# A hybrid decoder step on one core: identity turns into unread PSUM banks taken out of five stages

## Chip, cores and metric

The kernel runs on one core of one Trainium2 chip, as one launch with one program. Times are device microseconds (us) of that core. Every figure of time below is from runs of the kernel before, or from one execution of it taken by the hardware profiler.

## What is computed

One step of a one-layer decoder for a prompt of 1024 tokens and a sample group of 8 x 8 tokens that share all weights. In the reference, shortened:

```python
x = _layernorm(ALPHA * x + 0.5 * _swiglu(x, ffa_w_gate, ffa_w_up, ffa_w_down), ln1_g, ln1_b)
proj = x @ w_in                       # 1024 x 2208: queries, latent, rotary key, RWKV columns
y_mla = latent attention over the prompt, or over 16 cached pages per sample row
y_rw  = RWKV-7 recurrence with low-rank decay, gate and bonus
x = _layernorm(ALPHA * x + concat(y_mla, y_rw) @ w_out, ln2_g, ln2_b)
x = _layernorm(ALPHA * x + 0.5 * _swiglu(x, ffb_w_gate, ffb_w_up, ffb_w_down), ln3_g, ln3_b)
```

Outputs are both activations, the new latent and rotary-key rows, the recurrence states and the shift buffers. All of it is float32, with products kept precise by splitting operands into a high and a low part (`split3`: three products in place of one). A turn of the identity, the subject here, adds nothing to any of these: it transposes the constant `S.ident` into a bank of PSUM that no engine reads.

## The kernel before

Each engine runs its own instruction list in written order and waits on semaphores; there is no planner, so the order in the code is the order of the work. The stages follow one another on each engine: `ffn` "a" (tiles `_a`, 0 to about 765 us of the span), `in_projection` (`_pj`), `mla_prompt` (`_mp`), `mla_sample` (`_ms`), `rwkv` (`_rk`), `out_projection` (`_wo`), and `ffn` "b" (`_b`). The helper that the change removes, `turn_ident` (L4011 to L4014), issues `count` transposes of the 128 x 128 identity on TensorE, without a wait and without a semaphore. Its ten calls:

- `ffn`, L830, called in both instances: 28 turns after the last of nine input tiles has been transposed (`turn(k)`, L730) and before the first product `up_slot(0, 0)` (L763). The product waits for the low parts that VectorE makes of the transposed tiles (L1022), and for the first weight slot. ScalarE makes the high parts (`copy`, L844), GpSimd some low parts (L1229). The third product waits for a snapshot of the first that ScalarE takes (`snapshot`), after it has filled seven weight slots.
- `in_projection`: L1591, 9 turns after each of the five tiles of block 1 (`turn`, L1495); and L1612, 22 turns in block 0, between `lora(0, 3)` and `norm2(0, 0)` (L1551). The tiles of a block go TensorE, ScalarE (`x_hi`, L1628), VectorE (L1799), over two pairs of banks: tile n+2 waits for VectorE's part of tile n. The first product of the block is L1507. Column steps (`c_step`, L1525) double-buffer their split weights: ScalarE makes the high part (L1637), VectorE the low one (L1806), and both engines also work on the results of earlier steps in a fixed order, in which `key_norm` (L1694, L1695) of a head pair makes what `norm2` of this pair waits for.
- `mla_sample`: L2646, L2655 and L2668, 3 turns after each transposed group of cache pages (`turn_pages`, L2584, 8 groups for each of the first two pairs of rows); L2647, 6 turns more after the fourth group; and L2661, 9 turns between the projection of the queries to the latent space (L2659) and the first scores (L2594, L2596). Groups of pages alternate between two banks, which ScalarE (even) and VectorE (odd) copy out; the same engines do rotary work, maxima and exponentials in between.
- `rwkv`: L3285 and L3287, 5 and 6 turns beside the last two small steps of the sample attention, while VectorE masks the first scores (L3480 to L3484).

For example, in `mla_sample`:

```python
            for k in range(4):
                turn_pages(0, range(k, k + 1))
                S.turn_ident(nc, unused, 3)
            S.turn_ident(nc, unused, 6)
            pe.wait_ge(q_roped.h, q_roped.at(1))
```

Of the kernel before, what the change touches and what calls it, by code (L numbers as in the profile page):

```python
# [24 lines left out]
P = 128  # L25
# [297 lines left out]
def ffn(nc, S, blk, tag, x_src, wg, wu, wd, g_dram, b_dram, dst, scratch, before, last_stage):  # L323
# [5 lines left out]
    with ExitStack() as ctx:  # L329
# [18 lines left out]
        ps = ctx.enter_context(nc.psum_tensor(f"ps_{tag}", [P, 8, 512], F32))  # L348
# [367 lines left out]
        def _(pe):  # L716
# [109 lines left out]
            for k in range(NT):  # L826
                if before is not None and k in (0, 2):
                    before.free(pe, k // 2)
                turn(k)
            S.turn_ident(nc, ps[:, 2, :P], 28)  # L830
            for u in range(UNITS):
                for i in range(7):
                    up_slot(u, i)
# [481 lines left out]
def in_projection(nc, S, blk, before, x_src, w_in, A, rope_tab, prep, pend, bon, lat, shift_out, ckv_out, krope_out, sems, late, first):  # L1315
# [4 lines left out]
    with ExitStack() as ctx:  # L1320
# [35 lines left out]
        ps = ctx.enter_context(nc.psum_tensor("ps_pj", [P, 8, 512], F32))  # L1356
# [127 lines left out]
        def _(pe):  # L1484
# [59 lines left out]
            def norm2(b, p):  # L1544
                pe.wait_ge(sq_made.h, sq_made.at(b * NPAIR + p + 1))
                if p == 0:
                    pe.wait_ge(av_made.h, av_made.at(b * NPAIR + NPAIR - 1 + b))
                else:
                    pe.wait_ge(n2_max.h, n2_max.at(b * NPAIR + p))
                for q, (o, c) in enumerate(PIECES[b]):  # L1550
                    last = nc.tensor.matmul(ps[:, 4 + q, :c], block[:], sq[:, o:o + c], start=True, stop=True)  # L1551
                last.then_inc(n2_done.h, 1)
# [24 lines left out]
            for b in range(2):  # L1577
                if b == 0:
                    before.summed(pe, None)
                    turn(0)  # L1580
                    turn(1)
                    before.by_tile(pe, 0)
                    turn(2)
                    before.by_tile(pe, 1)
                    turn(3)
                    before.by_tile(pe, 2)
                    before.by_tile(pe, 3)
                else:
                    for n in BLOCKS[1]:
                        turn(n)  # L1590
                        S.turn_ident(nc, ps[:, 5, :P], 9)  # L1591
                pe.wait_ge(xlo_made.h, xlo_made.at(4 + 5 * b))
                if b == 1:
                    pe.wait_ge(n2_max.h, n2_max.at(NPAIR))
                    pe.wait_ge(bon_made.h, bon_made.at(1))
                    pe.wait_ge(lat_made.h, lat_made.at(4))
                for j in range(4):
                    m_step(b, j)
                c_step(b, 4)
                c_step(b, 5)  # L1600
                lora(b, 0)
                for p in range(NPAIR):
                    for j in range(3):
                        i = 6 + 3 * p + j
                        c_step(b, i)
                        if p == 0:
                            if j < 2:
                                lora(b, j + 1)
                            else:
                                lora(b, 3)  # L1610
                                if b == 0:
                                    S.turn_ident(nc, ps[:, 1, :P], 22)  # L1612
                                norm2(b, 0)
                        elif j == 1:
                            norm2(b, p)
                            bonus(b, p - 1)
                        lt = {(1, 0): 0, (1, 2): 1, (2, 1): 2, (2, 2): 3, (3, 1): 4}.get((p, j))
                        if lt is not None and lt < len(BLOCKS[b]):
                            turn_lat(BLOCKS[b][lt])
                bonus(b, NPAIR - 1)  # L1620
# [892 lines left out]
def mla_sample(nc, S, blk, lat, I, y_mla, sems, before, finished, used, group0):  # L2513
# [3 lines left out]
    with ExitStack() as ctx:  # L2517
# [16 lines left out]
        ps = ctx.enter_context(nc.psum_tensor("ps_ms", [P, 8, 512], F32))  # L2534
# [40 lines left out]
        def _(pe):  # L2575
# [67 lines left out]
            unused = ps[:, 7, :P]  # L2643
            for k in range(4):
                turn_pages(0, range(k, k + 1))
                S.turn_ident(nc, unused, 3)  # L2646
            S.turn_ident(nc, unused, 6)  # L2647
            pe.wait_ge(q_roped.h, q_roped.at(1))
            for h in range(H):
                nc.tensor.transpose(ps[:HD, 2, h * TS:(h + 1) * TS], qs[:, h, :HD], S.ident[:TS, :TS])  # L2650
# [1 line left out]
            last.then_inc(qt_done.h, 1)  # L2652
            for k in range(4, 8):
                turn_pages(0, range(k, k + 1))
                S.turn_ident(nc, unused, 3)  # L2655
            pe.wait_ge(qn_made.h, qn_made.at(1))
            before.outputs_read(pe)
            for h in range(H):
                last = nc.tensor.matmul(ps[:, 6, h * TS:(h + 1) * TS], wukT[:, h, :], qnT[:, h, :], start=True, stop=True)  # L2659
            last.then_inc(ql_done.h, 1)  # L2660
            S.turn_ident(nc, unused, 9)  # L2661
            pe.wait_ge(new_in.h, new_in.at(64))
            pe.wait_ge(qr_made.h, qr_made.at(2))
            pe.wait_ge(ql_made.h, ql_made.at(1))
            scores(0)
            for k in range(8):
                turn_pages(1, range(k, k + 1))
                S.turn_ident(nc, unused, 3)  # L2668
            for p in range(NPR):
                turn_probs(p)  # L2670
                if p + 1 < NPR:
# [206 lines left out]
def rwkv(nc, S, blk, prep, pend, bon, state_wkv, A, y_rw, states_out, sems, before, finished, group0):  # L2878
# [3 lines left out]
    with ExitStack() as ctx:  # L2882
# [22 lines left out]
        ps = ctx.enter_context(nc.psum_tensor("ps_rk", [P, 8, 512], F32))  # L2905
# [41 lines left out]
        def prompt(g):  # L2947
            return g < NP
# [77 lines left out]
        def _(pe):  # L3026
# [243 lines left out]
            for i in range(NGR + 1):  # L3270
                a = i if i < NGR else None
                b = i - 1 if 0 <= i - 1 < NGR else None
# [9 lines left out]
                    scores(a)  # L3282
                if a == 0:
                    before.last_turn()
                    S.turn_ident(nc, ps[:, 2, :P], 5)  # L3285
                    before.last_values()
                    S.turn_ident(nc, ps[:, 2, :P], 6)  # L3287
                if b is not None and prompt(b):
                    power16(b)
                if c is not None:  # L3290
# [693 lines left out]
class Shared:  # L3984
# [23 lines left out]
        self.rms_eps = ctx.enter_context(nc.sbuf_tensor("rms_eps", [P, 1], F32))  # L4008
        self.gn_eps = ctx.enter_context(nc.sbuf_tensor("gn_eps", [P, 1], F32))

    def turn_ident(self, nc, unused, count):  # L4011

        for _ in range(count):
            nc.tensor.transpose(unused, self.ident[:], self.ident[:])  # L4014


def make_constants(nc, S, blk):

# [115 lines left out]
```

## Time and profile before

| what | us |
|---|---|
| runs before | 2457.91, 2441.76, 2458.9 |
| median of the three | 2457.91 |
| the profiled execution, its own time | 2459.68 |
| its span, first to last instruction | 2458.0 |
| TensorE busy in the span | 2371.1 |
| VectorE busy | 1567.6 |
| ScalarE busy | 1012.3 |
| GpSimd busy | 432.8 |

The span is that of the instructions; 1.68 us of the execution's own time lie around it. The mean granted TensorE clock over the span is 0.986 of full speed. PE is TensorE, PEld its weight loads, DVE VectorE, ACT ScalarE, POOL GpSimd, SP the engine that issues most transfers. In a timeline a row is: start, duration, engine, line, operation, tiles written and read, shape, count, and in brackets the idle time of the engine before it with what ended it.

### The profile page before, as it was taken

Reading aid. Unit: us, or ns where it says so; the run is one execution under the profiler, and the core shown is the slowest. Engines: PE = TensorE matmul, PEld = TensorE weight load, DVE = VectorE, ACT = ScalarE, POOL = GpSimd, SP = SyncE. Lnnn points to the kernel's source line nnn. Section 1 sums busy time; section 2 is a strip of 40 time slices with the busy share of each in tenths; the row PEclk is TensorE's granted clock in tenths of the full one; section 3 lists DMA queues with packets and bytes.
Section 4 is the critical chain, followed back from the end, with each engine's and each line's share of the span. In section 5 each row is a group of like instructions: output and inputs, shape, how many; then the busy total and the mean of one; then the engine's idle time right before and its main releaser. Section 6 shows DMA issues by size and latency. Waiting matters only on the chain.

```text
span 2458.0 us, 52723 instructions
## 1 busy us (share of the span) xinstructions
PE 2371.1 (96%) x21093; PEld 2101.3 (85%) x21093; DVE 1567.6 (64%) x2730; ACT 1012.3 (41%) x1786; POOL 432.8 (18%) x421
## 2 busy tenths in 40 slices
PE   8999999999999999999999999999799999999997
PEld 7999999988878799666657988877799999998886
DVE  6777766565685847677633444463777776666568
ACT  5333333354545646433333333342533333345343
POOL 4232100000042212000000122333522210000005
PEclk8999999999999999999999999999899999999999
DMA  4465523397554444422122022244355552339653
GB/s 159 163 204 173 199 82 113 113 316 231 177 186 134 136 114 118 134 58 61 33 70 101 28 73 66 72 164 138 128 197 195 175 187 83 110 129 316 214 174 116
DMA packets 306657, 346.59 MB, mean 141 GB/s; under 512 B 39633, under 2 KB 206370, under 8 KB 304882
## 3 DMA queue, kind: packets, MB, share of 16 engines
q1 hardware_dynamic: 252946, 286.85, 36.2%
q10 hardware_dynamic: 52256, 53.62, 6.2%
q8 instruction: 166, 2.72, 0.5%
q0 software_dynamic: 1216, 2.80, 0.4%
q14 instruction: 73, 0.60, 0.1%
HBM read 244.25 MB, written 98.41 MB: 139 GB/s over the span
## 4 chain that ended last, share of the span: by engine, by line
PE 83%; DVE 8%; issue 4%; ACT 3%; POOL 1%; DMA 1%; SPq 0%; ACTq 0%; POOLq 0%; DVEq 0%
PE ps_b L763 18%; PE ps_a L763 17%; PE ps_a L473 6%; PE ps_b L473 6%; PE ps_rk L3077 6%; PE ps_pj L1525 4%; PE ps_wo L3872 4%; PE ps_mp L2265 3%; PE ps_mp L2291 2%; PE ps_pj L1507 2%; PE ps_mp L2279 1%; PE ps_rk L3167 1%; PE ps_mp L2250 1%; DVE W_a L1061 1%; PE ps_rk L3073 1%
## 5 line engine op out<-in xcount | busy, mean ns | idle before, releaser
L763 PE MATMUL ps_b<-X_b,W_b 128*128 128x272 f32 x3696 | 466.3, 289 | 4.5 <-DVE X_b L1022 3.9
L763 PEld LDWEIGHTS ps_b<-X_b,W_b 128*128 128x128 f32 x3696 | 464.9, 189 | 5.9 <-DVE X_b L1022 4.1
L763 PE MATMUL ps_a<-X_a,W_a 128*128 128x272 f32 x3696 | 465.4, 288 | 4.5 <-DVE X_a L1022 1.7
L763 PEld LDWEIGHTS ps_a<-X_a,W_a 128*128 128x128 f32 x3696 | 463.5, 189 | 6.4 <-DVE G_a L1079 3.0
L473 PE MATMUL ps_a<-W_a,H_a 128*128 128x512 f32 x924 | 216.1, 390 | 0.0
L473 PE MATMUL ps_b<-W_b,H_b 128*128 128x512 f32 x924 | 214.8, 389 | 1.0 <-DVE H_b L1108 1.0
L473 PEld LDWEIGHTS ps_b<-W_b,H_b 128*128 128x128 f32 x924 | 173.3, 188 | 37.3 <-DVE W_b L1061 1.4
L473 PEld LDWEIGHTS ps_a<-W_a,H_a 128*128 128x128 f32 x924 | 173.8, 188 | 36.0
L844 ACT ACTIVATE W_a<-wraw_a 128x512 fp32r<-128x512 f32 x154 | 95.8, 629 | 163.7 <-PE ps_a L763 65.1
L844 ACT ACTIVATE W_b<-wraw_b 128x512 fp32r<-128x512 f32 x154 | 95.8, 629 | 162.7 <-PE ps_b L763 64.4
L1061 DVE TENSOR_TENSOR W_b<-wraw_b,W_b 128x512 fp32r<-128x512 f32 x154 | 113.7, 744 | 69.4 <-ACT W_b L844 69.4
L1061 DVE TENSOR_TENSOR W_a<-wraw_a,W_a 128x512 fp32r<-128x512 f32 x154 | 111.9, 732 | 69.2 <-ACT W_a L844 69.2
L1061 DVE TENSOR_TENSOR W_a<-T_a,W_a 128x512 fp32r<-128x512 f32 x88 | 73.6, 836 | 45.8 <-ACT W_a L844 45.7
L1061 DVE TENSOR_TENSOR W_b<-T_b,W_b 128x512 fp32r<-128x512 f32 x88 | 71.7, 814 | 45.1 <-ACT W_b L844 45.0
L1219 POOL TENSOR_TENSOR hraw_a<-hraw_a 128x512 f32<-128x512 f32 x44 | 68.0, 1545 | 182.5 <-DMA hraw_a<-in_ffa_w_down 179.9
L1219 POOL TENSOR_TENSOR hraw_b<-hraw_b 128x512 f32<-128x512 f32 x44 | 67.0, 1523 | 181.7 <-DMA hraw_b<-in_ffb_w_down 179.1
L1525 PE MATMUL ps_pj<-xhi_pj,whi_pj 128*128 128x288 f32 (+1 forms) x336 | 94.1, 334 | 0.0
L844 ACT ACTIVATE G_b<-ps_b 128x544 f32<-128x544 f32 x66 | 41.2, 624 | 122.5 <-PE ps_b L763 122.5
L1525 PE MATMUL ps_pj<-xhi_pj,wlo_pj 128*128 128x288 f32 (+1 forms) x336 | 91.6, 327 | 0.0
L1525 PE MATMUL ps_pj<-xlo_pj,whi_pj 128*128 128x288 f32 (+1 forms) x336 | 91.5, 327 | 0.0
L844 ACT ACTIVATE G_a<-ps_a 128x544 f32<-128x544 f32 x66 | 41.2, 625 | 121.2 <-PE ps_a L763 121.2
L844 ACT ACTIVATE W_a<-T_a 128x512 fp32r<-128x512 f32 x88 | 55.2, 628 | 83.0 <-PE ps_a L763 66.7
(495 smaller groups left out, 4290.7 us busy)
## 6 DMA issues: line engine op xcount, KB each, us to landing
hraw_a<-hidden SPq DMA_DIRECT2D x77, 256.0 KB, 3.6
hraw_b<-hidden SPq DMA_DIRECT2D x77, 256.0 KB, 3.7
wraw_pj<-in_w_in SPq DMA_DIRECT2D x28, 512.0 KB, 3.7
wraw_a<-in_ffa_w_gate SPq DMA_DIRECT2D x22, 512.0 KB, 4.7
wraw_a<-in_ffa_w_up SPq DMA_DIRECT2D x22, 512.0 KB, 4.9
hraw_a<-in_ffa_w_down SPq DMA_DIRECT2D x22, 512.0 KB, 5.4
down_sums<-hraw_a SPq DMA_DIRECT2D x11, 1024.0 KB, 6.5
wraw_a<-down_sums SPq DMA_DIRECT2D x44, 256.0 KB, 2.9
```

The source lines that it names most:

```text
L473: last = nc.tensor.matmul(ps[:, banks_of(i)[a], :], hidden(s, hp)[:, a * P:(a + 1) * P], W[:, n % WC, wp, :], start=(i != 2 and j == 0 and ...
L763: last = nc.tensor.matmul(ps[:, bank + p, :PIECE], W[:, n % WC, wp, k * P:(k + 1) * P], operand(i, xp)[:, k, p * PIECE:(p + 1) * PIECE], s ...
L844: return nc.scalar.activation(out, src, ACT.Copy)
L1061: V.tensor_tensor(W[:, n % WC, 1, :], source(n), W[:, n % WC, 0, :].bitcast(F32), ALU.subtract).then_inc(Q.w_split.h, 1)
L1219: G_.tensor_tensor(hraw[:, out, :512], hraw[:, a, :512], hraw[:, b, :512], ALU.subtract).then_inc(Q.d_made.h, 1)
L1507: last = nc.tensor.matmul(ps[:r, mla_bank(b, n), :MLA_COLS], x[:, 2 * j + kk, cols], w[:, s % 2, kk * MLA_COLS:(kk + 1) * MLA_COLS], start ...
L1525: last = nc.tensor.matmul(ps[:, bank, :c], w[:, s % 2, k * P:(k + 1) * P], x[:, k, o:o + c], start=(k == 0 and n == 0), stop=(k == KD - 1 ...
L2250: last = nc.tensor.matmul(ps[:, 7, :], wq[:, u, a, :], lat[:, a, c], start=(a == 0), stop=(a == 1))
L2265: last = nc.tensor.matmul(ps[:, 2 * (i % 2) + c // 512, :w], qT[:, u, i * P:(i + 1) * P], kT[:, u, c:c + w], start=True, stop=True)
L2291: last = nc.tensor.matmul(ps[:, 6, i * HD:(i + 1) * HD], PT[:, i % 2, j, :], v, start=(j == 0), stop=(j == i))
L3077: return mm(out[pair_rows(k)], lhsT[pair_rows(k)], rhs[pair_rows(k)], start=start, stop=stop, tile_position=(W * k, W * k), skip_group_che ...
L3872: last = nc.tensor.matmul(ps[:r, out_bank(t) + c, :], a[:, s, k, :r], b[:, k, c * 512:(c + 1) * 512], start=(k == 0 and n == 0), stop=(k = ...
```

## The change

All ten calls of `turn_ident` and the helper are removed. No wait, semaphore, tile, transfer or other instruction is changed. The kernel issues 197 transposes fewer on TensorE (28 in each of the two `ffn`, 67 in `in_projection`, 63 in `mla_sample`, 11 in `rwkv`), each with its weight load.

```diff
@@ ffn
                 turn(k)
-            S.turn_ident(nc, ps[:, 2, :P], 28)
             for u in range(UNITS):
@@ in_projection
                     for n in BLOCKS[1]:
                         turn(n)
-                        S.turn_ident(nc, ps[:, 5, :P], 9)
...
                                 lora(b, 3)
-                                if b == 0:
-                                    S.turn_ident(nc, ps[:, 1, :P], 22)
                                 norm2(b, 0)
@@ mla_sample
             for k in range(4):
                 turn_pages(0, range(k, k + 1))
-                S.turn_ident(nc, unused, 3)
-            S.turn_ident(nc, unused, 6)
...
             for k in range(4, 8):
                 turn_pages(0, range(k, k + 1))
-                S.turn_ident(nc, unused, 3)
...
             last.then_inc(ql_done.h, 1)
-            S.turn_ident(nc, unused, 9)
...
             for k in range(8):
                 turn_pages(1, range(k, k + 1))
-                S.turn_ident(nc, unused, 3)
@@ rwkv
                     before.last_turn()
-                    S.turn_ident(nc, ps[:, 2, :P], 5)
                     before.last_values()
-                    S.turn_ident(nc, ps[:, 2, :P], 6)
```

## Rows read from the trace of the kernel before

**Rows 1.** The page, part 1: busy time, share of the span, instructions.
```profile
PE 2371.1 (96%) x21093; PEld 2101.3 (85%) x21093; DVE 1567.6 (64%) x2730; ACT 1012.3 (41%) x1786; POOL 432.8 (18%) x421
```
**Rows 2.** Line L4014: duration ns min/median/max, first and last start in us.
```profile
L4014 PE MATMUL ps_pj<-ident x67: 272/273/421, 788.4 to 863.8; 128*128 128x128 f32 x67
...
L4014 PE MATMUL ps_ms<-ident x63: 272/273/327, 1224.3 to 1253.1; 128*128 128x128 f32 x63
...
L4014 PE MATMUL ps_a<-ident x28: 273/418/473, 23.9 to 28.7; 128*128 128x128 f32 x28
...
L4014 PE MATMUL ps_b<-ident x28: 272/273/473, 1738.7 to 1742.9; 128*128 128x128 f32 x28
...
L4014 PE MATMUL ps_rk<-ident x11: 272/273/327, 1320.5 to 1322.8; 128*128 128x128 f32 x11
```
**Rows 3.** Windows: start:end length, busy (x) PE PEld DVE ACT POOL, PEclk, DMA, GB/s.
```profile
1739.00:1741.00 2.00, 2.00 (x11) 2.00 (x11) 2.00 (x5) 1.48 (x4) 2.00 (x3) 0.50 0.02 4
1741.10:1743.00 1.90, 1.90 (x19) 1.80 (x17) 1.51 (x3) 1.33 (x3) 1.90 (x3) 1.00 0.00 0
1743.20:1747.00 3.80, 0.00 (x0) 0.00 (x0) 3.70 (x7) 1.35 (x7) 2.63 (x3) 1.00 0.00 0
1748.00:1751.00 3.00, 3.00 (x15) 3.00 (x14) 2.27 (x5) 1.76 (x4) 1.20 (x2) 0.50 0.00 0
1751.50:1754.50 3.00, 3.00 (x26) 3.00 (x25) 2.99 (x5) 2.22 (x5) 0.00 (x0) 1.00 0.02 5
```
**Rows 4.** Timeline, TensorE, from the turns of ffn "a" to its third product.
```profile
23.93 5.04 PE L4014 MATMUL ps_a<-ident 128*128 128x128 f32 x28
...
30.71 3.27 PE L763 MATMUL ps_a<-X_a,W_a 128*128 128x272 f32 x24 [1.74 <-DVE X_a L1022]
...
38.23 12.00 PE L763 MATMUL ps_a<-X_a,W_a 128*128 128x272 f32 x94 [0.82 <-issue]
```
**Rows 5.** Timeline, block 0 of the projection, around its 22 turns.
```profile
787.50 1.06 ACT L1637 ACTIVATE whi_pj<-wraw_pj 128x1024 fp32r<-128x1024 f32 x1 [3.46 <-PE ps_pj L1525]
...
788.39 2.62 PE L4014 MATMUL ps_pj<-ident 128*128 128x128 f32 x22
...
797.79 0.69 DVE L1928 TENSOR_TENSOR kkn_pj<-kkn_pj,rn_pj 128x512 f32<-128x512 f32 x1 [2.59 <-ACT rn_pj L1721]
...
802.88 0.71 ACT L1695 ACTIVATE sq_pj<-Kc_pj,vecs_pj 128x512 f32<-128x512 f32 x1
...
803.64 1.12 PE L1551 MATMUL ps_pj<-sq_pj,block_pj 128*128 128x512 f32 x2 [0.37 <-ACT sq_pj L1695]
```
**Rows 6.** Timeline, block 1 of the projection: a tile, its 9 turns, the first product.
```profile
852.98 1.35 PE L1495 MATMUL ps_pj<-ident,xin_pj 128*128 128x128 f32 x8 [2.67 <-ACT t_pj L1660]
...
859.26 1.15 PE L4014 MATMUL ps_pj<-ident 128*128 128x128 f32 x9
859.46 1.03 ACT L1628 ACTIVATE xhi_pj<-ps_pj 128x1024 fp32r<-128x1024 f32 x1 [0.83 <-PE ps_pj L1495]
...
860.52 1.23 DVE L1799 TENSOR_TENSOR xlo_pj<-ps_pj,xhi_pj 128x1024 fp32r<-128x1024 f32 x1 [0.63 <-ACT xhi_pj L1628]
...
864.31 0.46 PE L1507 MATMUL ps_pj<-whi_pj,xhi_pj 128*128 128x416 f32 x1 [0.28 <-DVE xlo_pj L1799]
```
**Rows 7.** Timeline, sample attention: a late bank, 9 turns, first scores, a late bank.
```profile
1227.11 0.63 PE L2584 MATMUL ps_ms<-ident,ck_si 128*128 128x128 f32 x4 [0.76 <-DVE ckT_ms L2694]
...
1227.57 1.15 PE L4014 MATMUL ps_ms<-ident 128*128 128x128 f32 x9
...
1236.48 1.12 PE L2594 MATMUL ps_ms<-kr_si,qr_ms 64*128 64x512 f32 x2
...
1251.63 0.63 PE L2584 MATMUL ps_ms<-ident,ck_si 128*128 128x128 f32 x4 [1.14 <-ACT ckT_ms L2708]
```
**Rows 8.** Timeline, TensorE in the recurrence, a pause that no engine ends.
```profile
1446.74 0.62 PE L3056 MATMUL ps_rk<-IN_rk 64*64 64x64 f32 x25 [2.38 <-issue]
```
**Rows 9.** Waits of TensorE in the recurrence: total us, times, longest us.
```profile
PE ps_rk L3077 <- issue: 3.9, 4, 2.5
```

More of the change, by code:

```diff
@@ L4009, in __init__ @@
         self.gn_eps = ctx.enter_context(nc.sbuf_tensor("gn_eps", [P, 1], F32))
-    def turn_ident(self, nc, unused, count):
-        for _ in range(count):
-            nc.tensor.transpose(unused, self.ident[:], self.ident[:])
 def make_constants(nc, S, blk):
```

## The prediction

> **What bounds the kernel now.** I read the page's busy times first: TensorE is busy for 2371.1 us of a span of 2458.0 (96%), VectorE for 1567.6 [rows 1]. So most of the time is TensorE's, and what is taken off it could be worth its full length, but only where TensorE is not about to wait for another engine anyway. The second view is that of the helper's line: 197 turns in five stages, all between other work of TensorE [rows 2]. The third, the granted clock by stretches, shows what else a turn may do. Full speed is 2.4 GHz, 0.50 is 1.2 GHz. In ffn "b" the turns begin at 1.2 GHz and the clock rises during them (0.50 up to 1741.00, 1.00 from 1741.10) while TensorE does nothing but turn the identity. Then TensorE stands idle for 3.8 us, and soon after its next work has begun the clock is at 0.50 again, until it is back by 1751.5 [rows 3]. So a turn costs time on TensorE and can buy clock, and idle time loses it. The timelines of the six places say which of the two counts there.
>
> **What a turn costs.** At 2.4 GHz 19 turns fit into 1.90 us (0.10 to 0.11 us each), at 1.2 GHz 11 into 2.00 us (0.18 to 0.21) [rows 3]. The two ffn have 4.8 and 4.2 us from the first to the last of their 28 [rows 2], the 22 take 2.4 [rows 5], and the other 119 at 0.107 us take 12.7 and one more for the group at the low clock: about 25 us in all. That is the most that the removal can give.
>
> **What a low clock costs.** In the first products of ffn "b", 15 are counted in 3.0 us at 0.50 and 26 in 3.0 us at 1.00 [rows 3]. A stretch at the low clock so loses 42% of its length. The low stretch of those rows is a little over 3 us long and loses 1.3 to 1.5 us; where idle time goes on into the next work, I allow up to 6 us, 2.6 lost.
>
> **Place by place** (minus is faster).
>
> *ffn "a", 28 turns.* They run from 23.93 for 5.04 us, and the first product starts at 30.71, after 1.74 us of idle time ended by VectorE's low part [rows 4]. That work doesn't depend on the turns, so the product starts at 30.71 without them: gain 0. But TensorE would have stood idle for 6.8 us rather than 1.74, so I take the start to be at 1.2 GHz: 1.3 to 2.6 us lost. Cover is there: the third product starts after 0.82 us idle at 38.23, so 0.8 of it is free [rows 4]. 0 to +1.8; I take +1.0.
>
> *Projection, block 0, 22 turns.* They take 788.39 to 790.8. Without them `norm2(0, 0)` and the next column step start 2.4 us earlier. Who is late next is ScalarE: it works without a pause from 787.50, released by a column step before the turns, through its table loads and exponentials until it has made `rn` at about 797.7; VectorE goes on from there at 797.79, and ends in the squares of the next head pair at 802.88 to 803.6, for which `norm2(0, 1)` waits until 803.64 [rows 5]. None of this hangs on the turns. So TensorE arrives 2.4 us earlier at the same wait: gain 0, and its idle time there grows from 0.37 to about 2.7 us. An idle time of 2.67 us stands before the turns of block 1 [rows 6], one of 3.8 us cost the clock [rows 3]; 1.74 us in ffn "a" is the longest of my rows with work soon after it that I count as harmless. 2.7 us, followed by the eight tiny products of the bonus, I take as too long: 0 to +3.0, taken +2.0.
>
> *Projection, block 1, 45 turns.* A tile costs TensorE 8 turns of its own (about 0.9 us) and 9 of the identity (0.97), and ScalarE's rows show the cadence, 1.86 us with 0.83 us idle. Without the nine, the ring over two bank pairs sets the pace: 0.95 + 1.03 + 1.23 us and some 0.3 us for three hand-overs, halved, is 1.75 us. The first product at 864.31 would come 1.9 us earlier at full clock, most of it from the first two tiles, where the turns run at 1.2 GHz [rows 6]. But block 1 starts after 2.67 us of idle time, and five short bursts with pauses need not bring the clock back as the dense turns do. At 1.2 GHz the start is about 1.0 us earlier and the first products then lose 1.3 to 2.6 us. -1.9 to +1.6; taken +1.0 (1.0 gained, 2.0 lost).
>
> *Sample attention, 63 turns.* Up to the first scores the 9 turns at 1227.57 go (1.1 us), since the queries that follow them are ready; each group of 3 that lies directly ahead of ready work gives 0.3; the 9 ahead of the scores at 1236.48 give 0.2, because ScalarE's copy takes most of their place: -2.2 in all. In the second set of pages the pace is VectorE's maxima and ScalarE's exponentials: the seventh group waits for ScalarE's copy until 1251.63 [rows 7]; only the turns behind it and a shorter copy queue ahead of it give something, -0.9. Against that, eight groups of four turns with pauses of up to 1.1 us between them [rows 7] are thin work, and the clock stood at 1.00 with the extra turns in. I take 0.7 for the first part and 2.0 for the second. -3.1 to +2.2; taken -0.4.
>
> *Recurrence, 11 turns.* The first 5 cover a copy of ScalarE, gain 0; the 6 end 0.3 us later than the mask they cover. -1.1 to 0; taken -0.3.
>
> *ffn "b", 28 turns.* Again nothing waits for them; the product waits for VectorE until 1747, with 3.8 us idle already in the kernel before, after which the clock falls all the same [rows 3]. What is added is only that the low stretch begins at the first product and may last longer: 0 to +1.5, taken +0.7.
>
> **The sum.** +1.0 + 2.0 + 1.0 - 0.4 - 0.3 + 0.7 = +4.0 us. The profiled execution took 2459.68 us (span 2458.0 and 1.7 around it), so 2463.7 in its terms. It lies 1.8 above the median of the three runs, 2457.91; on the median, 2461.9, and I say 2462: the turns' 25 us are nearly all under cover, and the clock they held is worth about as much as the little that isn't. The ends of the places add up to -6.1 and +10.1.
>
> **Rivals.**
>
> *The clock does not follow the identity turns; only their own time counts.* Then the gains stand alone: -1.9 - 3.1 - 0.3 is -5.3, 2452.6. For it: the clock was also lost in ffn "b" in spite of the turns. Against it: the rise during them [rows 3]. The Trainium skill, in "TensorE: Matmul & The Clock Gate", Part 4 on PE-mode transposes, says that a transpose does not count as activity the way other matmuls do and doesn't bring the full clock; by that rule this rival would be right, and the trace disagrees with it at 1741. 20%.
>
> *The pauses in the recurrence go elsewhere.* TensorE has pauses there that no engine ends, such as 2.38 us before 1446.74 [rows 8]; the list of waits has four of them at line L3077 alone, the longest 2.5 us [rows 9]. I read them as late arrival of instructions behind a large load. 394 instructions fewer ahead of them move each boundary of TensorE's instruction stream against the loads. A pause costs 2.4 us and, where the clock falls behind it, some 2 more. If two go, 2462 - 9 = 2453: 12%. If two come, 2471, which is the case slower than before: 15%. It would reach 1% only with five more, +22 us. Against both: nothing says that the number of them changes, what there is now came of the same accidents of place.
>
> *All turns lie on the path after all:* 2457.9 - 25 = 2433. ffn's waits for VectorE speak against it at two places with 56 turns [rows 3, 4]. 3%.
>
> My own case keeps 50%: 2455 to 2468 by its likelier bounds.
>
> **How the numbers follow.** The predicted time is that of my case. The range takes in the rivals on both sides, from a little above halfway into the combined gains (2446) to two more pauses on top of the upper values (2474). About 1% is what a measurement of this kernel can tell from no change, as its own runs lie 17 us apart. Faster by over 1% is the last rival alone, 0.03; slower by over 1% needs many pauses or clock lost everywhere for long, 0.05; the rest, 0.92, is within 1%.
>
> **What would show it.** Right: the first product of ffn "a" still about 30.7 us into the span, and at 0.50; in block 0 `norm2(0, 1)` idle for about 2.7 us before it with the squares as releaser, and a low clock behind it; block 1 with a tile cadence of 1.75 to 2.1 us in place of 1.86; the first scores of the sample attention some 2 us earlier against its start; a mean clock below 0.986. Wrong: a full clock at all these places with the same or a shorter time (then the first rival), a changed number of unexplained pauses in the recurrence (the second), or a span shorter by over 15 us.

## The result, and the profile after

The changed kernel takes 2466.22 us (median of 20 runs, 2455.17 to 2474.33), the kernel before on the same chip 2455.98 (20 runs, 2441.76 to 2460.53). The ratio is 1.0047, 95% interval 1.0035 to 1.0058: slower by 11.5 us (8.6 to 14.2). I had said +4.0 us. So the direction, the range and "within 1%" held, and the size was less than half of what came.

Two executions of the changed kernel were profiled, and they are the fastest and the slowest of all its runs: 2455.17 us at a mean clock of 0.984, and 2476.51 us at 0.975. The fences here are of the first unless said otherwise; the second is the run e5_again below. First page, part 1, of the first execution; against [rows 1] only TensorE's line has moved:

```profile
PE 2347.0 (96%) x20896; PEld 2077.6 (85%) x20896; DVE 1567.4 (64%) x2730; ACT 1014.0 (41%) x1786; POOL 432.1 (18%) x421
```

TensorE is busy for 24.1 us less, about what the 197 turns took (I had said 25), yet this execution is only 4.5 us faster than the profiled one of the kernel before, and the median is slower. In the second execution TensorE is busy for 2366.7 us, only 4.4 us less than before: the same instructions, 19.7 us more. The next fence is TensorE's timeline of the same execution at the places of the turns (start, duration, engine, line, what, count, idle time before it with its releaser). Lines have moved up by 1 to 4 here, and by 9 in the recurrence, where the lines L3077 and L3056 of [rows 8, 9] are now L3068 and L3047.

```profile
30.80 9.46 PE L763 MATMUL ps_a<-X_a,W_a 128*128 128x272 f32 x61 [6.33 <-DVE X_a L1021]
...
802.95 2.08 PE L1550 MATMUL ps_pj<-sq_pj,block_pj 128*128 128x512 f32 x2 [2.75 <-ACT sq_pj L1691]
...
855.88 2.76 PE L1494 MATMUL ps_pj<-ident,xin_pj 128*128 128x128 f32 x16 [1.74 <-ACT t_pj L1656]
859.43 3.65 PE L1494 MATMUL ps_pj<-ident,xin_pj 128*128 128x128 f32 x16 [0.79 <-DVE xlo_pj L1795]
...
866.05 0.45 PE L1506 MATMUL ps_pj<-whi_pj,xhi_pj 128*128 128x416 f32 x1 [1.53 <-DVE xlo_pj L1795]
...
1236.57 1.09 PE L2590 MATMUL ps_ms<-kr_si,qr_ms 64*128 64x512 f32 x2 [0.84 <-issue]
...
1741.32 14.96 PE L763 MATMUL ps_b<-X_b,W_b 128*128 128x272 f32 x106 [9.00 <-DVE X_b L1021]
```

In ffn "a" the first product starts at 30.80 where it started at 30.71 [rows 4], with 6.33 us idle ahead of it in place of 1.74: the work left, the start stayed. The products begin at the low clock, which lasts to 34.2 (first line of the next fence), and the third product starts at 38.47 in place of 38.23. In block 0, `norm2(0, 1)` now waits 2.75 us for ScalarE's squares, where it waited 0.37 [rows 5], and its two matmuls take 2.08 us in place of 1.12. In block 1 the first product comes 10.17 us after the first tile, before 11.33 [rows 6]: 1.2 us gained, where I had said 1.0. In ffn "b" the wait for VectorE grew from 3.9 to 9.00 us. What such waits do to the clock is in the windows of this execution (start:end length, busy time and count of PE, PEld, DVE, ACT, POOL, then the granted clock, DMA share, GB/s):

```profile
30.80:34.20 3.40, 3.40 (x15) 3.40 (x16) 2.67 (x6) 1.86 (x5) 2.63 (x5) 0.50 0.01 2
...
803.00:812.00 9.00, 9.00 (x23) 6.79 (x24) 7.53 (x14) 7.64 (x12) 2.59 (x7) 0.50 0.86 247
854.00:860.00 6.00, 3.47 (x21) 3.04 (x21) 5.52 (x8) 3.88 (x6) 0.79 (x2) 0.74 0.28 87
...
1223.00:1255.00 32.00, 25.09 (x149) 14.45 (x148) 10.90 (x21) 10.67 (x22) 1.96 (x4) 1.00 0.17 45
```

The same stretch of block 0 in the kernel before, and its sample attention:

```profile
803.60:813.60 10.00, 9.96 (x48) 8.04 (x49) 8.02 (x15) 8.64 (x13) 2.58 (x7) 1.00 0.79 224
...
1223.00:1255.00 32.00, 29.38 (x206) 20.51 (x204) 10.25 (x19) 10.66 (x22) 1.07 (x3) 1.00 0.17 44
```

TensorE is busy all of the 9 us behind `norm2(0, 1)` in both kernels, and gets through 23 matmuls at 0.50 where it got through 48 in 10 us at 1.00. Busy time doesn't show this loss; count and clock do. The tiles of block 1 run at a mean of 0.74, with 3.47 us of work in 6. The sample attention kept the full clock in this execution and came out 3.4 us shorter (with the turns it takes 98.1 to 99.9 us over seven profiles, here 95.8). In the second execution the clock fell there, and the stage came out longer. The windows of that second execution, from just before the scores to just behind them:

```profile
1238.00:1242.00 4.00, 3.16 (x20) 2.12 (x21) 0.57 (x1) 0.63 (x2) 0.00 (x0) 1.00 0.16 45
1242.20:1256.00 13.80, 13.80 (x30) 3.47 (x27) 1.40 (x2) 0.00 (x0) 0.00 (x0) 0.50 0.20 53
```

The scores had begun at 1240.61 at full clock, after 0.84 us idle; from about 1242 on they ran at 1.2 GHz, TensorE busy without a gap, and the clock stayed down for some 17 us. This is the largest single loss of that execution, and a comparison with the first profile alone would have missed it.

The table adds up, from the clock records of the traces, how long the clock was at its low level in each stage, and the length of two stages, in us. A low stretch counts in the stage in which it begins, and a stage lasts from its first matmul to the first of the next. Low time while TensorE is idle costs nothing, so a row is a hint, not a sum.

| execution | its time | low: ffn "a" | projection | sample attention (length) | recurrence (length) | ffn "b" |
|---|---|---|---|---|---|---|
| before | 2459.68 | 13.7 | 6.8 | 0 (99.3) | 17.1 (279.7) | 17.1 |
| after, first | 2455.17 | 17.1 | 23.9 | 0 (95.8) | 6.8 (274.0) | 20.5 |
| after, second | 2476.51 | 17.1 | 23.9 | 20.5 (105.4) | 23.9 (282.1) | 23.9 |

### The profile page after: what moved, and what is told of

Read it like the earlier page. It is cut to its first block, busy times and chain, and to the rows that moved or that the text cites. A ratio compares the mean times of both kernels' runs of the same rounds, so it can differ in the third digit from the quotient of the medians.

```text
span 2453.5 us, 52329 instructions
## 1 busy us (share of the span) xinstructions
PE 2347.0 (96%) x20896; PEld 2077.6 (85%) x20896; DVE 1567.4 (64%) x2730; ACT 1014.0 (41%) x1786; POOL 432.1 (18%) x421
## 4 chain that ended last, share of the span: by engine, by line
PE 83%; DVE 7%; issue 4%; ACT 3%; POOL 1%; DMA 1%; SPq 0%; ACTq 0%; POOLq 0%; DVEq 0%
PE ps_a L763 18%; PE ps_b L763 18%; PE ps_b L473 7%; PE ps_a L473 6%; PE ps_rk L3068 6%; PE ps_pj L1524 5%; PE ps_wo L3861 4%; PE ps_mp L2261 3%; PE ps_mp L2287 2%; PE ps_pj L1506 2%; PE ps_mp L2275 1%; PE ps_mp L2246 1%; PE ps_rk L3158 1%; PE ps_rk L3064 1%; PE ps_b L805 1%
## 5 line engine op out<-in xcount | busy, mean ns | idle before, releaser
L1802 DVE TENSOR_TENSOR wlo_pj<-wraw_pj,whi_pj 128x1024 fp32r<-128x1024 f32 (+1 forms) x36 | 43.5, 1208 | 74.1 <-ACT whi_pj L1633 74.1
```

The costliest lines, as they stand in the source:

```text
L1802: V.tensor_tensor(wlo[:, s % 2, :n], wraw[:, s % WR, :n], whi[:, s % 2, :n].bitcast(F32), ALU.subtract).then_inc(w_split.h, 1)
```

## The experiments

Each kernel is the kernel before with the edit shown, unless said otherwise, and each ratio is against runs of the kernel before on the same chip at the same time. A ratio of 1.001 is 2.5 us.

### The parts one by one

**e1_block0.** The 22 turns of projection block 0 out, nothing else.

```diff
-                                if b == 0:
-                                    S.turn_ident(nc, ps[:, 1, :P], 22)
```

> The kernel before without the 22 turns of projection block 0 alone. Clock theory: norm2(0, 0) comes 2.4 us earlier, norm2(0, 1) then waits about 2.7 us for ScalarE's squares, a low clock of about 10 us follows it (as in the profile of the changed kernel) and the kernel is 2 to 4.5 us slower. Rival, only the turns' own time counts: no low clock behind norm2(0, 1), and the time is that of before within 1 us. Rival, pauses in the recurrence move: the projection is as long as before, and what differs arises after the sample attention.

Measured: 2463.84 us, ratio 1.0023 (1.0010 to 1.0036), so +5.7 us (2.5 to 8.8). Its timeline, `norm2(0, 1)`, and a window behind it:

```profile
807.52 1.13 PE L1551 MATMUL ps_pj<-sq_pj,block_pj 128*128 128x512 f32 x2 [2.72 <-ACT sq_pj L1693]
```
```profile
809.80:813.00 3.20, 3.20 (x9) 2.42 (x9) 3.20 (x8) 3.18 (x6) 1.54 (x5) 0.50 0.95 269
```

The 2.7 us of idle time and the low clock behind them are there. In this execution the clock was down for 3.4 us only, in the two of the changed kernel for 10.2 and 6.8. "Only the turns' own time counts" is out. How much the same idle time costs differs from execution to execution. The link itself does not: behind `norm2(0, 1)` the clock is low in all three profiles without the 22 turns ahead of it (this one and the two of the changed kernel) and in none of the eleven that have them, there or moved. The size is less well placed. By the mean clocks (0.9854 on average, 0.9870 for the kernel before beside it) these runs have 7.9 us more at the low level, about 3.3 us of time, and this execution, the slowest of its twelve (2469.01 us), is longer than the profiled one of before mainly in other stages (the recurrence takes 285.7 us against 279.7).

**e6_move22.** The same 22 turns, put where the idle time arises.

```diff
-                                if b == 0:
-                                    S.turn_ident(nc, ps[:, 1, :P], 22)
                                 norm2(b, 0)
                         elif j == 1:
+                            if b == 0 and p == 1:
+                                S.turn_ident(nc, ps[:, 1, :P], 22)
                             norm2(b, p)
```

> The 22 turns of projection block 0 moved from ahead of norm2(0, 0) to just ahead of norm2(0, 1), where their absence left TensorE idle for 2.8 us. Clock theory: the idle time is filled, no low clock behind it, and the time is that of before within 2 us (against +5.6 us without the 22). Rival, the earlier place was needed, or the 5.6 us came from elsewhere (pauses in the recurrence, instruction stream): as slow as without the 22, or slower.

Measured: 2457.33 us, ratio 0.9991 (0.9974 to 1.0007). Timeline and window:

```profile
803.82 2.56 PE L4014 MATMUL ps_pj<-ident 128*128 128x128 f32 x22
...
806.74 1.12 PE L1551 MATMUL ps_pj<-sq_pj,block_pj 128*128 128x512 f32 x2 [0.35 <-ACT sq_pj L1695]
```
```profile
802.00:812.00 10.00, 9.64 (x56) 7.95 (x55) 9.46 (x16) 7.50 (x13) 3.08 (x7) 1.00 0.49 136
```

With the idle time filled again the clock stays at 1.00 and the loss is gone. Ahead of `norm2(0, 0)` nothing was needed: the turns there only delayed TensorE by 2.4 us, so that it came to the squares just in time. It is the length of the wait that counts, not the place of the turns.

**e2_block1.** The 45 turns of block 1 out.

```diff
                         turn(n)
-                        S.turn_ident(nc, ps[:, 5, :P], 9)
```

> The kernel before without the 45 turns of projection block 1 alone. Clock theory: the first product of the block about 2 us earlier than before against the block's start, then up to 3 us lost at a low clock: -2 to +2 us, and I take +1. Rival, only their own time counts: -1.9 us. Rival, pauses in the recurrence: any difference arises after the sample attention, in steps of about 2.4 us.

Measured: 2457.64 us, ratio 1.0003 (0.9987 to 1.0019). Timeline of the block's start and its first product, and the windows on both sides of the latter:

```profile
854.75 1.94 PE L1495 MATMUL ps_pj<-ident,xin_pj 128*128 128x128 f32 x16 [2.21 <-ACT t_pj L1659]
...
863.92 0.72 PE L1507 MATMUL ps_pj<-whi_pj,xhi_pj 128*128 128x416 f32 x1 [1.41 <-DVE xlo_pj L1798]
```
```profile
853.00:866.00 13.00, 6.86 (x46) 6.04 (x47) 9.38 (x11) 6.27 (x9) 0.79 (x2) 0.92 0.46 134
864.00:868.00 4.00, 4.00 (x13) 3.88 (x14) 0.00 (x0) 0.00 (x0) 0.00 (x0) 0.58 0.00 0
```

From the first tile to the first product 9.17 us, before 11.33 [rows 6]: 2.2 us gained. Then the products run at the low clock, down for 3.4 us, which at 42% is 1.4 us given back. The trade is as forecast, and the rest is below what the measurement can tell. The kernel before has 3.4 us of low clock as well, in the tiles (853.6 to 857.0, from the clock records) rather than behind them, so part of the 2.2 us is clock and not the turns' own time.

**e3_sample.** The 63 turns of the sample attention out.

```diff
                 turn_pages(0, range(k, k + 1))
-                S.turn_ident(nc, unused, 3)
-            S.turn_ident(nc, unused, 6)
...
-                S.turn_ident(nc, unused, 3)
...
-            S.turn_ident(nc, unused, 9)
...
-                S.turn_ident(nc, unused, 3)
```

> The kernel before without the 63 turns of the sample attention alone. From the profile of the changed kernel, where this stage came out about 3.7 us shorter: -3.7 to -2 us for the kernel. Clock theory as in my prediction: thin work between pauses loses the clock in this stage and takes most of it back, -1 to +1 us. Rival, only their own time counts: -3.1 us or more, clock 1.00 throughout the stage.

Measured: 2462.47 us, ratio 1.0028 (1.0010 to 1.0045), +6.9 us (2.5 to 11.1). Both numbers that I gave, from the first profile and from my prediction, are missed, and so is the rival's. Timeline at the first scores, and windows:

```profile
1239.44 2.04 PE L2594 MATMUL ps_ms<-kr_si,qr_ms 64*128 64x512 f32 x2 [1.01 <-issue]
```
```profile
1224.00:1236.00 12.00, 9.42 (x57) 5.53 (x56) 3.54 (x9) 4.15 (x8) 1.96 (x4) 0.88 0.16 39
1237.00:1240.00 3.00, 1.99 (x9) 1.74 (x9) 0.00 (x0) 0.60 (x1) 0.00 (x0) 0.52 0.18 50
1240.00:1252.00 12.00, 12.00 (x19) 2.38 (x18) 1.23 (x1) 0.00 (x0) 0.00 (x0) 0.50 0.19 51
```

The thin first part (9.42 us busy of 12, in bits between waits) loses the clock at 1237, and the scores then run at 1.2 GHz to about 1261: two of them take 2.04 us in place of 1.12 [rows 7]. The stage takes 108.0 us against 99.3. The mean clock of the runs falls into two groups: ten of twelve lie at 0.979 to 0.984 and take 2460.7 to 2474.8 us, two at 0.987 and take 2453.6 and 2455.7. The link to the turns shows in the profiles: with at least the 39 turns up to the first scores in place, nine of nine profiles have the full clock over the scores; with all 63 out, two of three have not (this one and the second of the changed kernel).

**e4_ffn.** The 28 turns out of both ffn.

```diff
                 turn(k)
-            S.turn_ident(nc, ps[:, 2, :P], 28)
```

> The kernel before without the 28 turns in each of the two ffn. Clock theory: first products of ffn a still at 30.7 us and at 0.50, those of ffn b behind 9 us of idle time and at 0.50 for longer than before: together +1.7 us by my prediction, up to +3.3, so about +0.1%. Rival, only their own time counts: 0, since the product waits for VectorE's low parts anyway. If the changed kernel's 10 us come mostly from here, this run is over 5 us slower.

Measured: 2462.29 us, ratio 1.0025 (1.0009 to 1.0042), +6.1 us (2.2 to 10.3). First products in its timeline:

```profile
30.75 1.50 PE L763 MATMUL ps_a<-X_a,W_a 128*128 128x272 f32 x5 [7.11 <-DVE X_a L1021]
...
1743.74 16.43 PE L763 MATMUL ps_b<-X_b,W_b 128*128 128x272 f32 x111 [8.60 <-DVE X_b L1021]
```

Waits and starts are as expected, and ffn "b" is 1.9 us longer than before. This execution is the third fastest of the twelve (2457.77 us), and it doesn't show the other 4 us. The runs' mean clock is lower, 0.9833 on average, the kernel before beside it 0.9870, which is 18 us more at the low level. Much of that costs nothing, because TensorE is idle meanwhile, as in this low stretch around the start of ffn "b", half of it without work:

```profile
1721.60:1748.90 27.30, 13.72 (x63) 12.51 (x64) 22.46 (x39) 19.08 (x40) 23.14 (x21) 0.50 0.38 127
```

Over the two ffn, 20 to 24 us of low clock fall on an idle TensorE in the three profiles without the turns (this one and the two of the changed kernel), and 5 to 13 us in the eight with 28. Some 12 of the 18 us are so explained and free. The first products of both ffn together run at the low clock for 6.4 to 9.7 us without the turns and for 3.4 to 10.6 us with them, 1.9 us more on average, which is under 1 us of time. So the traces show 1 to 3 us of the 6.1, and where the rest arises stays open. By the last sentence of the expectation the changed kernel's loss would come mostly from here; block 0 and the sample attention cost as much each, so it doesn't.

### Which turns hold the clock in the sample attention

Three kernels split the 63: 30 among the first eight groups of pages (ahead of the scores, in bits), 9 straight ahead of the scores, 24 in the second set of pages.

**e9_no24.** The 24 out, 39 kept.

```diff
                 turn_pages(1, range(k, k + 1))
-                S.turn_ident(nc, unused, 3)
```

> In the sample attention only the 24 turns of the second set of pages (3 after each group) are out; the 39 of the first part stay. If the thin work up to the first scores is what loses the clock: full clock throughout the stage, 0 to -1.5 us. Rival, as my prediction placed it, the second set loses the clock (it holds only four turns of pages between pauses of 1.1 us): a low clock in the last 15 us of that part, +1 to +3 us.

Measured: 2456.15 us, ratio 1.0000 (0.9986 to 1.0014); clock 1.00 in its windows up to the end of the second set:

```profile
1236.00:1255.00 19.00, 15.51 (x81) 7.63 (x80) 6.37 (x11) 5.84 (x14) 0.00 (x0) 1.00 0.19 53
```

With the other 39 in place, the second set needs no turns. I had put the larger loss (2.0 of 2.7 us) there: the wrong place.

**e7_keep9.** Only the 9 kept, 30 and 24 out.

```diff
-                S.turn_ident(nc, unused, 3)
-            S.turn_ident(nc, unused, 6)
...
-                S.turn_ident(nc, unused, 3)
...
-                S.turn_ident(nc, unused, 3)
```

> In the sample attention only the 9 turns ahead of the first scores are kept, the other 54 are out. Clock theory, the last stretch before the scores decides: full clock through the scores, -1 to -3 us against before. Rival, the thin work of the whole first part decides: the clock falls at the scores as with all 63 out, +4 to +7 us. Rival, only own time counts: -2.5 us.

Measured: 2463.03 us, ratio 1.0023 (1.0004 to 1.0041). The clocks fall into groups once more: seven of twelve runs at 0.984 or below, 2462.0 to 2475.4 us; five at 0.985 and above, 2453.9 to 2458.7. The profiled execution is the fastest (2453.90 us) and has 1.00 over the scores. The 9 alone may hold the clock in some executions and not in others; that the slow runs lose it at the scores isn't shown.

**e12_keep30.** The 30 kept, 9 and 24 out.

```diff
-            S.turn_ident(nc, unused, 9)
...
-                S.turn_ident(nc, unused, 3)
```

> In the sample attention 30 turns are kept, those between the first eight groups of pages; the 9 ahead of the first scores and the 24 of the second set are out. Complement of the run that kept the 9 alone. If the turns among the thin work hold the clock and the 9 don't: full clock at the scores in the profile and in all runs, -0.5 to -2 us. Rival, both are needed: the clock falls at the scores in part of the runs, +1 to +5 us.

Measured: 2470.99 us (6 runs), ratio 1.0058 (1.0041 to 1.0075), +14.2 us; against e9_no24, timed beside it, 15 us for nine turns of some 1.1 us together. Both expectations fall. Two windows of its profile, the scores and the recurrence:

```profile
1236.00:1256.00 20.00, 15.66 (x83) 7.93 (x82) 6.16 (x11) 6.36 (x14) 0.00 (x0) 1.00 0.18 50
1320.00:1600.00 280.00, 263.73 (x7245) 239.68 (x7240) 127.85 (x330) 96.13 (x202) 59.99 (x48) 0.95 0.19 61
```

This execution (2468.77 us) kept the clock over the scores and was slow in the recurrence: low for 30.7 us there, 285.1 us long. It has the highest mean clock of the six, 0.985; the other five have 0.980 to 0.982, so some 15 to 25 us more at the low level, about what the scores lost in e3_sample. But they take only 0 to 3 us longer than this execution, so that the scores lost it in them is a guess. Of the 14.9 us between this profile and that of e9_no24, 9.5 lie in the recurrence (285.1 us against 275.6) and 0.7 in the sample attention. And e3_sample leaves out these 33 turns and 30 more, and costs half as much (1.0010 to 1.0045 against 1.0041 to 1.0075). So the 15 us are not shown to be the price of nine turns in front of the scores. Why this kernel's recurrence was slow stays open; one trace can't tell a habit of this kernel from the scatter of all (below).

### More turns in place of fewer

**e8_more.** 36 turns in ffn "a", 60 in ffn "b".

```diff
-            S.turn_ident(nc, ps[:, 2, :P], 28)
+            S.turn_ident(nc, ps[:, 2, :P], 36 if tag == "a" else 60)
```

> More turns rather than fewer: 36 in place of 28 in ffn a, 60 in place of 28 in ffn b, so that the idle time ahead of the first product (1.74 and 3.8 us) is filled. Clock theory: the first products of ffn b run at full clock, 1.4 us gained there and up to 1 us in ffn a, -1 to -2.5 us. Rival, only their own time counts: 0, or slower where the turns overrun the wait (under 1 us).

Measured: 2454.47 us, ratio 0.9993 (0.9976 to 1.0011). Timeline and window in ffn "b":

```profile
1732.18 7.90 PE L4014 MATMUL ps_b<-ident 128*128 128x128 f32 x60
1740.90 4.27 PE L763 MATMUL ps_b<-X_b,W_b 128*128 128x272 f32 x29 [0.82 <-DVE X_b L1022]
```
```profile
1741.50:1745.00 3.50, 3.37 (x27) 3.19 (x26) 2.77 (x5) 1.88 (x4) 1.60 (x2) 1.00 0.00 0
```

The first products of ffn "b" run at 2.4 GHz here, where they ran at 1.2 in the kernel before [rows 3]. The place does what the clock theory says; its 1.4 us are too few for the measurement. Other profiles bear it out. With 36 and 60 turns the first products of both ffn are at the full clock in three of three (this one and the two below). With 28, those of ffn "a" run partly at the low clock in five of eight, and those of ffn "b" in seven of eight. So 28 turns, which end 1.7 and 3.9 us ahead of the product in the kernel before, often don't hold the clock, and turns up to the product do.

**e10_fill.** e8_more's turns, e6_move22's place, and two idle times ahead of the projection's blocks filled.

```diff
                     before.summed(pe, None)
+                    S.turn_ident(nc, ps[:, 0, :P], 36)
                     turn(0)
...
                 else:
+                    S.turn_ident(nc, ps[:, 5, :P], 24)
                     for n in BLOCKS[1]:
```

> No turn is taken out. 36 and 60 turns in the two ffn as in the run with more of them, the 22 of block 0 moved to just ahead of norm2(0, 1), and two idle times ahead of projection blocks filled as well: 36 turns ahead of the first tile of block 0 (4.1 us idle, waiting for a transfer) and 24 ahead of the first tile of block 1 (2.7 us idle). Clock theory: four low stretches of 3.4 to 6.8 us go, mean clock up by 0.003 to 0.005, -4 to -8 us against before. Rival, own time counts only: 0 to +1 us.

Measured: 2455.24 us, ratio 0.9998 (0.9985 to 1.0011). Block 1 does what was expected (timeline, and a window over its start, in which the clock of the kernel before has a mean of 0.87):

```profile
849.67 2.82 PE L4016 MATMUL ps_pj<-ident 128*128 128x128 f32 x24
...
861.96 0.46 PE L1507 MATMUL ps_pj<-whi_pj,xhi_pj 128*128 128x416 f32 x1 [0.28 <-DVE xlo_pj L1801]
```
```profile
853.00:866.00 13.00, 12.72 (x102) 12.20 (x101) 6.36 (x7) 4.71 (x5) 0.00 (x0) 1.00 0.47 135
```

The whole projection has no low stretch (6.8 us before), and is 2.4 us shorter in this pair of profiles. The mean clock over the runs rose by 0.0016, from 0.9872 to 0.9888, not by 0.003 to 0.005, and the kernel's time didn't follow. That expectation is missed.

**e11_fill_no24.** The edits of e10_fill, and the 24 turns of the second set out.

```diff
                 turn_pages(1, range(k, k + 1))
-                S.turn_ident(nc, unused, 3)
```

> The fills of the run sent with it, with the 24 turns of the second set of pages out. If those 24 hold no clock: another 0 to -1.5 us against that run. Rival, they do: 1 to 3 us slower than that run.

Measured: 2451.59 us, ratio 0.9982 (0.9969 to 0.9994), 4.4 us faster than before (1.5 to 7.6). It is faster than both kernels, the only version here whose interval lies below 1. Against e10_fill it is 3.7 us at the medians, more than the 24 turns were expected to be worth; with intervals of some 3 us on either, that difference isn't settled.

### The same program twice

**e5_again.** The changed kernel, profiled and timed once more.

> The changed kernel, all 197 turns out, profiled once more; no edit. Its one profile so far kept the full clock in the sample attention, while the kernel with only these 63 turns out lost it there for 23.9 us. Clock theory: all parts cost again, about +10 us, and this execution may show the loss in the sample attention too (stage 8 to 9 us longer) or not: whether it comes differs from execution to execution, and the mean clocks of the runs fall into groups. Rival, the cost is pauses in the recurrence: they are more and longer than in the kernel before.

Measured: 2471.28 us (6 runs), ratio 1.0057 (1.0034 to 1.0080). TensorE's waits in the recurrence that no engine ends (total us, times, longest, as in [rows 9]), of this execution:

```profile
PE ps_rk L3158 <- issue: 3.6, 2, 2.0
PE ps_rk L3068 <- issue: 2.5, 1, 2.5
PE ps_rk L3047 <- issue: 2.2, 1, 2.2
PE ps_rk L3210 <- issue: 1.0, 1, 1.0
```

and of the first execution of the same program:

```profile
PE ps_rk L3210 <- issue: 4.1, 2, 2.2
PE ps_rk L3068 <- issue: 2.7, 2, 2.3
PE ps_rk L3047 <- issue: 2.1, 1, 2.1
PE ps_rk L3158 <- issue: 1.9, 2, 1.6
```

With smaller ones these are 6 pauses of 9.5 us and 7 of 10.8 us, at the same four lines; the kernel before has 8 of 11.3 us. In all 14 profiles of this study there are 6 to 9, of 7.4 to 14.2 us, whether turns were taken out or added. So the pauses stay, and don't carry the result. What differs more is the clock: 0 to 30.7 us low in the recurrence over the 14 profiles, which at 42% is 0 to 12.9 us. The stage's length goes with it, from 268.5 us with no low clock (e11_fill_no24) to 285.1 with 30.7 (e12_keep30). That would be enough for most of the 19 us by which the 20 runs of the kernel before differ; that it is their cause was not tested.

## Why the prediction was right, and where its sum fell short

**Own time and clock apart.** A mean clock c means that a share 2(1 - c) of the span was at the low level, and by [rows 3] 42% of that is lost. The six runs of e5_again have a mean of 0.9777 and 2471.6 us: 110 us low, 46.3 lost. The 29 runs of the kernel before beside them have 0.9874 and 2458.2: 62 us low, 26.0 lost. So by the mean clock alone the low level costs 20.3 us, and all else gives 6.9 back, together +13.4. That is an upper bound for both, since the mean clock also counts low time over an idle TensorE, of which the kernel without turns has some 12 us more in the two ffn (e4_ffn above). Without these 12 us the clock costs about 15 us and all else gives 2 back. My terms split the same way: -4.4 for the turns' own time (1.0 in block 1, 3.1 in the sample attention, 0.3 in the recurrence), and +8.4 for the clock. The signs were right, the gain was within what can be told (2 to 7 us), and the clock's price was about half of what it is (15 to 20 us).

**By place.**

- *Block 0*, +2.0 (bounds 0 to +3.0): measured +5.7 (2.5 to 8.8). The mechanism came out row for row: same wait, idle 2.75 us, low clock behind it. What was mis-sized is the length of the low stretch: I allowed at most 6 us, from the short ones of [rows 3]; the changed kernel's profiles show 10.2 and 6.8 us, and 9 us of fully busy work in the first of them didn't end it. Not all of the 5.7 us is placed, though: low clock behind this wait explains some 1.4 us in the profile of e1_block0, 3 to 4 us in those of the changed kernel.
- *Block 1*, +1.0: measured +0.7 (-3.2 to 4.7); the profile has 2.2 gained and 1.4 lost, and the measurement can't tell the two apart. In the profiles of the changed kernel the tiles ran at the low clock as I had assumed, with 1.2 us gained, and the clock was low for 10.2 us in all, over the tiles and the first products.
- *Sample attention*, -0.4 (bounds -3.1 to +2.2): measured +6.9 (2.5 to 11.1). This is the step that failed. The prediction saw thin work, and priced the lost clock at 2.7 us, most of it in the second set of pages. The runs show it ahead of the scores, which are dense: once the clock is down there it stays down for 17 to 24 us, and the stage takes 9.6 and 12.1 us longer than in the execution that kept it (95.8). The second set's turns are worth nothing while the other 39 stay (e9_no24), so e3_sample's loss hangs on those 39. Which of them hold the clock isn't settled: e7_keep9 and e12_keep30 are both slower than before, and the one profile of each has the full clock over the scores.
- *The two ffn*, +1.7: measured +6.1 (2.2 to 10.3). Starts and waits as forecast, and the third product of ffn "a" 0 to 0.7 us later, inside my bounds. The profiles show 1 to 3 us, about what I had forecast; the rest of the 6.1 has no place that a trace shows. My account took 1.74 us of idle time in ffn "a" for harmless; with the 28 turns in place its first products run partly at the low clock in five of eight profiles all the same.
- *Recurrence*, -0.3: not tried alone.

The four parts add up to +19.4 us, the whole is +11.5 and +14.0 in its two measurements. The intervals (3 to 4 us on each) leave room for both to be the same; whether parts overlap isn't settled. The low time of the parts does add up: by the mean clocks 8, 3, 20 and 18 us more than the kernel before beside them, 49 together, and 48 in e5_again.

**The signs that I had named.** The first product of ffn "a" is at 30.80 us and at 0.50; block 0 idles for 2.75 us and is at 0.50 behind it; the first scores come 2.9 us earlier against the stage's start than in the profile before, and 1.8 to 1.9 earlier than in four others with the same turns, where I had said some 2; and all 20 runs have a mean clock of 0.984 or less.

**The rivals.** That the clock doesn't follow the turns (2452.6) is out: e6_move22 brings the clock back with turns alone, as the rise at 1741 in [rows 3] had said. So the sentence of the Trainium skill in "TensorE: Matmul & The Clock Gate", Part 4, that transposes don't bring the full clock, doesn't hold for the identity turns of this kernel. The same page, in "A second HAM failure mode: psum-queue depth-cycling", says that short idle times between groups of matmuls can make the clock swing; the sample attention agrees (9.42 us busy of 12, in bits, then 0.50 over the scores), and I had not weighed it. Pauses that move in the recurrence (2453 or 2471) are no cause that any of the 14 profiles shows: their number and length don't follow the turns. Their number did change, 8 before and 7 and 6 after, but so it does among all the kernels here (6 to 9). Whether fewer instructions alone cost something by where the pauses then fall was not tried by itself; e2_block1 and e9_no24, with 45 and 24 turns fewer and no change in time, speak against it. That all turns lie on the path (2433) is out by the starts of the first products.

## What to carry to other kernels

An identity turn under a wait costs next to nothing, and what it may hold is the clock of the work behind it. Don't price that by one low stretch: the same wait in block 0 was followed by 3.4, 6.8 and 10.2 us of low clock in three executions. Put the turns straight ahead of the instruction that waits, as many as the wait is long (turns that end early held the clock in ffn "b" in one of eight profiles, turns up to the product in three of three), above all where bits of work with pauses lead into a long dense stretch; where another wait of the same engine follows, they need not delay anything. And where the clock decides, one profile is one draw: compare the mean clocks of all runs before reading a stage's gain from a trace, and count only the low time in which TensorE works.

## What the runs showed of the hardware

- The clock, once down, can stay down under full work: 13.8 us of gapless scores at 0.50 (30 matmuls) in the changed kernel, 12 us in e3_sample, 9 us in block 0. The first products of ffn "b" had it back within some 3 us [rows 3]. Why one stretch recovers and another doesn't isn't shown.
- The same program meets the same idle time and keeps the clock in one execution and loses it in another: sample attention 95.8 and 105.4 us. The mean clocks of e3_sample's runs form two groups, 0.979 to 0.984 and 0.987.
- Idle time with turns up to its end kept the full clock behind it in every profile that has them: block 0 in three of three with the 22 moved (e6_move22, e10_fill, e11_fill_no24), the first products of both ffn in three of three (e8_more, e10_fill, e11_fill_no24).
- Low clock and cost are not the same: in e4_ffn 13.6 of a low stretch of 27.3 us fall on an idle TensorE.
- Two kernels that differ in nine turns, 1.1 us of TensorE's time, lie 15 us apart (e9_no24 and e12_keep30). How that comes about isn't shown.
